# The transposed chunk inverse of the delta stage: VectorE block transposes in place of TensorE products

## The chip, the cores and the metric

One core of one Trainium2 chip. The metric is device time in microseconds for one launch of the whole kernel; the median of three runs stands for it.

## The reference, cut to what matters

One encoder layer: a combined projection, a bidirectional gated DeltaNet and a neighbourhood attention, an output projection, and a mixture of experts. The change lies in the DeltaNet, where a unit lower triangular 64x64 matrix is inverted for every chunk and head (8 chunks, 8 heads, 2 directions).

```python
SEQ, D_MODEL, HEAD_DIM, DN_CHUNK = 512, 1024, 64, 64     # all float32
def gated_delta_rule_chunked(q, k, v, g, beta):
    ...
    decay = jnp.where(incl, jnp.exp(jnp.where(incl, diff, 0.0)), 0.0)
    k_beta = k * beta[..., None]
    m = jnp.where(strict, jnp.einsum("bhnid,bhnjd->bhnij", k_beta, k) * decay, 0.0)
    t_inv = lax.linalg.triangular_solve(m + eye, jnp.broadcast_to(eye, m.shape), left_side=True,
                                        lower=True, unit_diagonal=True)
    u = jnp.einsum("bhnij,bhnje->bhnie", t_inv, v * beta[..., None])
    w = jnp.einsum("bhnij,bhnjd->bhnid", t_inv, k_beta * jnp.exp(g_cum)[..., None])
    ...
    def step(state, xs):
        v_new = u_c - jnp.einsum("bhcd,bhde->bhce", w_c, state)
        ...
```

## The kernel before

The stages run one after another: projection, attention, delta, routing, experts, finish. The delta stage works on two streams (even and odd chunks), each tile 128x512: both directions on the two halves of the partitions, eight heads of 64 columns. A chunk's inverse `u` is built by doubling: blocks of size 2 are made by `first_join`, then five joins double the block size. Each join forms `x = -(M * t)` on TensorE, evicts it by ScalarE, multiplies `x` with `u` on TensorE, and puts the product's new blocks into `u` with a predicated copy on VectorE; `t`, the transposed inverse, is kept beside `u` by a product of its own and a predicated copy of its own in joins 0 to 3. A call of `per_direction` is 16 products of 64x64, which the profile shows as 32 matmul records, since each float32 product has two. The two streams are interleaved in a fixed order on each engine, the odd one three slots behind; four iterations of `steps` handle eight chunks, and each ends with products that pass the state from chunk to chunk.

Of the kernel before, what the change touches and what calls it, by code (L numbers as in the profile page):

```python
# [24 lines left out]
ACT = mybir.ActivationFunctionType  # L25
AX = mybir.AxisListType

P = 128
T = 512
# [7 lines left out]
CH = 64  # L37
# [5 lines left out]
WC = 32  # L43
QB = 48
NG, EG, NE = 4, 8, 32
# [3 lines left out]
LEVELS = 6  # L49
# [12 lines left out]
def constants():  # L62

    i = np.arange(P)
    ci = i % CH
    half = i // CH
    same = half[:, None] == half[None, :]
    fwd = (half == 0)[:, None]
    r, c = ci[:, None], ci[None, :]
    j = np.arange(CH)[None, :]  # L70
    out = {
        "ident": np.eye(P),
        "fold": np.concatenate([np.eye(CH)] * 2),
        "after": same * np.where(fwd, r > c, r < c),
        "upto": same * np.where(fwd, r <= c, r >= c),
        "uptoc": np.where(half[:, None] == 0, r <= j, r >= j),
        "halves": same * 1.0,
    }
    levels, levelst = [], []
    for s in range(LEVELS):  # L80
        b = 2 ** s
        pair = (r // (2 * b)) == (j // (2 * b))

        f = pair & ((j // b) % 2 == 1) & ((r // b) % 2 == 0)
        g = pair & ((j // b) % 2 == 0) & ((r // b) % 2 == 1)
        levels.append(np.where(half[:, None] == 0, f, g))
        if 1 <= s < LEVELS - 1:
            levelst.append(np.where(half[:, None] == 0, g, f))
    out["levels"] = np.stack(levels, 1).reshape(P, LEVELS * CH)
    out["levelst"] = np.stack(levelst, 1).reshape(P, (LEVELS - 2) * CH)  # L90

    q = i % WIN
    masks = []
    for delta, base in ((0, 0), (-8, 16), (-16, 48)):
        col = base + q
        c0 = np.clip(col - WIN // 2, 0, GRID_W - WIN)
        k = base + delta + np.arange(WC)
        ok = (k[None, :] >= c0[:, None]) & (k[None, :] < c0[:, None] + WIN)
        masks.append(np.where(ok, 0.0, NEG))
    out["window"] = np.stack(masks, 1).reshape(P, 3 * WC)  # L100
    out["slots"] = np.broadcast_to(np.arange(T)[None, :], (P, T))
    out["experts"] = np.broadcast_to(np.arange(NE)[None, :], (P, NE))
    out["before"] = (i[:, None] < i[None, :]) * 1.0
    out["ones"] = np.ones((P, P))
    out["tiles"] = np.broadcast_to(np.arange(1, T // SL)[None, :] * SL, (P, T // SL - 1))
    return {k: np.ascontiguousarray(v, dtype=np.float32) for k, v in out.items()}
# [2 lines left out]
CONST = {}  # L109
_at = 0  # L110
for _k, _w in (("ident", P), ("fold", CH), ("after", P), ("upto", P), ("uptoc", CH), ("halves", P),
               ("levels", LEVELS * CH), ("levelst", (LEVELS - 2) * CH), ("window", 3 * WC), ("slots", T), ("experts", NE), 
               ("before", P), ("ones", P), ("tiles", T // SL - 1)):
    CONST[_k] = (_at, _w)
    _at += _w
# [722 lines left out]
JOINS = LEVELS - 1  # L838
# [1 line left out]

INV = 1 + 2 * JOINS
SKEW = 3


# [5 lines left out]
def delta(k):  # L852
# [6 lines left out]
    qkv = k.view(M_QKV, 3 * FC, T)  # L859
    mix = k.view(M_MIX, 2 * FC, T)  # L860
    zT = k.view(M_Z, FC, T)
    ident, uptoc, fold, levels, levelst = (k.const(n) for n in ("ident", "uptoc", "fold", "levels", "levelst"))
    egc, etail, elast = k.misc(STEPS * NH), k.misc(STEPS * NH), k.misc(STEPS * NH)
    g_flat = k.g.rearrange("p s h -> p (s h)")
    beta_flat = k.beta.rearrange("p s h -> p (s h)")
# [1 line left out]
    class Stream:  # L867


        def __init__(self, s):  # L870
            def buf(at, *shape):
                return k.view(s * D_ODD + at, *shape)
            self.tokens = buf(D_TOKENS, 3, FC, 2 * CH)
            self.ma = buf(D_MA, NH, 2, CH)
            (self.u, self.t, self.x, self.kg, self.kt, self.qg, self.qt, self.w, self.v, self.new, self.g, self.beta,
             self.e, self.old) = (buf(at, NH, CH) for at in (
                 D_U, D_T, D_X, D_KG, D_KT, D_QG, D_QT, D_W, D_V, D_NEW, D_G, D_BETA, D_E, D_OLD))
            self.next = k.view((1 - s) * D_ODD + D_OLD, NH, HD)
            self.banks = k.banks[4 * s:4 * s + 4]
            names = ("g", "beta", "tokens", "decay", "score", "exp", "em", "ma", "tok", "v", "kg", "qg", "u0", "t0",  # L880
                     "t0out", "x", "xout", "tt", "tjoin", "uu", "ujoin", "w", "wout", "q", "qout", "new", "newout",
                     "o", "oout", "ds", "scaled", "state")
            self.s = {n: k.sem(f"s_{n}{s}") for n in names}

# [9 lines left out]
    s_turn = k.sem("s_turn")  # L894
    ITS = STEPS // 2

    def flat(ap):
        return ap.rearrange("p a b -> p (a b)")

    def by_head(bank):  # L900
        return bank[:, :].rearrange("p (h j) -> p h j", j=CH)

    with nc.Block() as block:
# [55 lines left out]
        def _(pe):  # L959
# [8 lines left out]
            def per_direction(bank, left, right):  # L968

                for h in range(NH):  # L970
                    for d, rows in enumerate(HALVES):
                        mm = pe.matmul(bank[rows, h * CH:(h + 1) * CH], left[rows, h, :], right(rows, h, d),  # L972
                                       start=True, stop=True)
                return mm

            def of(buf):
                return lambda rows, h, d: buf[rows, h, :]
# [33 lines left out]

            def invert(st, it, n):
                s, b = st.s, st.banks
                if n == 0:
                    pe.wait_ge(s["u0"], it * 2 + 2)
                    per_direction(b[2], st.u, unit).then_inc(s["t0"], 1)
                    return
                j = (n - 1) // 2
                if n % 2:
                    if j == 0:  # L1020
                        pe.wait_ge(s["t0out"], it + 1)
                    else:
                        pe.wait_ge(s["tjoin"], it * (JOINS - 1) + j)
                    per_direction(b[0], st.ma[:, :, 1, :], of(st.t)).then_inc(s["x"], 1)
                    return
                pe.wait_ge(s["xout"], it * JOINS + j + 1)
                if j == 0:
                    pe.wait_ge(s["qg"], it + 1)
                else:
                    pe.wait_ge(s["ujoin"], it * JOINS + j)  # L1030
                if j < JOINS - 1:
                    per_direction(b[2], st.u, of(st.x)).then_inc(s["tt"], 1)
                per_direction(b[1], st.x, of(st.u)).then_inc(s["uu"], 1)

            def weights(st, it):
# [34 lines left out]
            def steps(it, last):  # L1070
                even, odd = streams
                for n in range(INV + SKEW):
                    if n < INV:
                        invert(even, it, n)
# [36 lines left out]
        def _(act):  # L1111
# [29 lines left out]
                act.activation(flat(st.v), st.banks[1][:, :], ACT.Copy).then_inc(st.s["v"], 1)  # L1141

            def invert(st, it, n):
                if n == 0:
                    act.wait_ge(st.s["t0"], it + 1)
                    act.activation(flat(st.t), st.banks[2][:, :], ACT.Copy).then_inc(st.s["t0out"], 1)
                elif n % 2:
                    act.wait_ge(st.s["x"], it * JOINS + (n + 1) // 2)
                    act.activation(flat(st.x), st.banks[0][:, :], ACT.Copy, scale=-1.0).then_inc(st.s["xout"], 1)  # L1149

            def weights(st, it):
# [41 lines left out]
        def _(dve):  # L1193
# [27 lines left out]
            def first_join(n, it):  # L1221
                st = streams[n]
                s = st.s
                dve.wait_ge(s["ma"], it * 2 + 2 + START)
                mask = levels[:, 0:CH].unsqueeze(1).to_broadcast([P, NH, CH])
                dve.scalar_tensor_tensor(st.u, st.ma[:, :, 1, :], -1.0, mask, ALU.mult, ALU.mult).then_inc(s["u0"], 1)
                dve.wait_ge(s["u0"], it * 2 + 1)
                dve.tensor_tensor(st.u, st.u, fold.unsqueeze(1).to_broadcast([P, NH, CH]), ALU.add).then_inc(s["u0"], 1)

            def per_row(e, n, it):  # L1230
                return e[:, bass.ds(it * (2 * NH) + n * NH, NH)].unsqueeze(2).to_broadcast([P, NH, HD])
# [12 lines left out]
            def join(n, it, j):  # L1244
                st = streams[n]
                s = st.s

                def mask(of, at):
                    return of[:, at * CH:(at + 1) * CH].bitcast(U32).unsqueeze(1).to_broadcast([P, NH, CH])

                if j < JOINS - 1:
                    dve.wait_ge(s["tt"], it * (JOINS - 1) + j + 1)
                    dve.sem_inc(s_turn, 1)
                    dve.copy_predicated(st.t, mask(levelst, j), by_head(st.banks[2])).then_inc(s["tjoin"], 1)
                dve.wait_ge(s["uu"], it * JOINS + j + 1)
                dve.sem_inc(s_turn, 1)
                dve.copy_predicated(st.u, mask(levels, j + 1), by_head(st.banks[1])).then_inc(s["ujoin"], 1)

            def state(n, it):
                st = streams[n]  # L1260
# [839 lines left out]
```

## Time and profile before

| | us |
|---|---|
| median of three runs | 1149.07 (1146.99 to 1149.96) |
| the profiled execution, own time | 1141.53 |
| its span in the profile | 1139.6 |
| TensorE busy in the span | 927.7 (81%) |
| VectorE busy in the span | 433.4 (38%) |
| ScalarE busy in the span | 282.4 (25%) |
| GpSimd busy in the span | 179.4 (16%) |

The delta stage lies between about 313 and 507 us of the span (first and last record of its products). The page's shares are means over six stages with different limits, so what counts here is read from a stretch inside the delta stage. PE is TensorE's matmul, PEld its weight load, DVE VectorE, ACT ScalarE, POOL GpSimd. `upper` and `lower` are the two large memory regions of the kernel, `bank` is PSUM.

### The profile page before, as it was taken

The page shows a single profiled execution, that of the slowest core. Times are in us where ns is not written, and L with a number is a line of the kernel's source. Part 1 is how long each engine was busy: PE and PEld are TensorE (multiplying, and loading weights), DVE is VectorE, ACT ScalarE, POOL GpSimd, SP SyncE. Part 2 cuts the span into 40 slices and gives each one's busy share as a digit, 9 for nine tenths or more (in the row PEclk, how much of TensorE's full clock was granted, in tenths as well). Part 3 has the DMA queues.
Part 4 walks back from the last instruction along what each step waited for, and adds up shares of the span by engine and source line. Part 5 has one row for each costly group of instructions (what it writes and reads, how often), then busy time and mean ns, then how long its engine had stood idle before and what let it go on. Part 6 is the DMA issues. An engine that isn't in the chain of part 4 may idle for free. (4 is left out here: it accounts for less than half of the span.)

```text
span 1139.6 us, 31873 instructions
## 1 busy us (share of the span) xinstructions
PE 927.7 (81%) x13600; PEld 606.3 (53%) x13601; DVE 433.4 (38%) x802; ACT 282.4 (25%) x544; POOL 179.4 (16%) x149
## 2 busy tenths in 40 slices
PE   3599999977799999989966997599898677696930
PEld 0477776554488989984433553254454333353410
DVE  1689923887555564631643111011111101011105
ACT  3222221125622222230221321122222111121203
POOL 0333433232121040000001000000000000000014
PEclk9899999988899999999997998899898988898875
DMA  9845546100410000009157799999999999999945
GB/s 346 291 145 183 191 148 221 57 0 1 80 41 3 4 4 4 4 18 407 58 221 266 270 406 406 408 407 406 405 405 406 408 408 405 407 407 406 405 162 196
DMA packets 88333, 268.32 MB, mean 235 GB/s; under 512 B 13568, under 2 KB 13824, under 8 KB 88000
## 3 DMA queue, kind: packets, MB, share of 16 engines
q1 hardware_dynamic: 80480, 256.86, 58.9%
q0 software_dynamic: 7776, 10.30, 2.7%
q8 instruction: 65, 1.06, 0.4%
q14 instruction: 12, 0.10, 0.0%
HBM read 258.93 MB, written 8.14 MB: 234 GB/s over the span
## 5 line engine op out<-in xcount | busy, mean ns | idle before, releaser
L1842 PE MATMUL bank<-upper 128*32 128x256 f32 x2048 | 139.8, 434 | 60.9 <-DMA upper<-in_w_up 57.7
L381 PE MATMUL bank<-parts 128*128 128x512 f32 x672 | 160.2, 397 | 9.2 <-ACT upper L476 9.2
L381 PEld LDWEIGHTS bank<-parts 128*128 128x128 f32 x672 | 126.3, 190 | 42.3 <-ACT upper L476 9.4
L1842 PEld LDWEIGHTS bank<-upper 128*32 128x32 f32 x2048 | 73.3, 124 | 125.3 <-issue 86.6
L1891 POOL DMA_DIRECT2D rows<-upper x46 | 32.0, 695 | 467.1 <-issue 255.8
L1825 PE MATMUL bank<-upper 128*32 128x256 f32 x1504 | 101.1, 387 | 5.2 <-DVE upper L1931 4.5
L355 POOL TENSOR_TENSOR parts<-upper,parts 128x1024 fp32r<-128x1024 f32 x28 | 70.5, 2520 | 149.6 <-DVE parts L546 149.6
L1907 ACT ACTIVATE upper<-bank 128x128 f32<-128x128 f32 x46 | 12.8, 278 | 309.0 <-PE bank L1842 309.0
L1941 DVE TENSOR_TENSOR upper<-upper,bank 128x128 f32<-128x128 f32 x46 | 13.2, 288 | 180.1 <-ACT upper L1907 180.1
L972 PE MATMUL bank<-upper 64*64 64x64 f32 x2304 | 77.1, 218 | 3.5 <-ACT upper L1149 2.8
L1842 PE MATMUL bank<-lower,upper 128*32 128x256 f32 x896 | 57.1, 412 | 24.1 <-DMA lower<-in_w_up 18.6
L972 PEld LDWEIGHTS bank<-upper 64*64 64x64 f32 x2304 | 72.0, 135 | 4.4 <-ACT upper L1149 3.3
L1859 PE MATMUL bank<-lower,upper 128*32 128x256 f32 x1056 | 71.0, 384 | 0.0
L972 PE MATMUL bank<-lower 64*64 64x64 f32 x2048 | 69.1, 219 | 0.9 <-issue 0.8
L1944 DVE COPY upper<-bank 128x256 f32<-128x256 f32 x46 | 19.6, 425 | 132.0 <-PE bank L1832 132.0
L972 PEld LDWEIGHTS bank<-lower 64*64 64x64 f32 x2048 | 64.5, 135 | 2.7 <-issue 1.7
L1825 PEld LDWEIGHTS bank<-upper 128*32 128x32 f32 x1504 | 44.5, 111 | 36.3 <-DVE upper L1931 4.8
L595 DVE SCALAR_TENSOR_TENSOR upper<-upper 128x512 f32<-128x512 f32 x48 | 60.2, 1255 | 1.7
L1489 PE MATMUL bank<-upper 128*128 128x512 f32 x128 | 57.7, 609 | 2.0 <-PEq L166 2.0
L1907 ACT ACT_TABLE_LOAD x46 | 59.0, 1283 | 0.8
L1842 PEld LDWEIGHTS bank<-lower,upper 128*32 128x32 f32 x896 | 30.5, 119 | 49.9 <-issue 33.0
L368 PE MATMUL bank<-upper 128*32 128x512 f32 x192 | 26.8, 690 | 21.6 <-DMA upper<-in_w_ada 21.6
(293 smaller groups left out, 1092.7 us busy)
## 6 DMA issues: line engine op xcount, KB each, us to landing
lower<-in_w_down SPq DMA_DIRECT2D x22, 2048.0 KB, 25.0
upper<-in_w_up SPq DMA_DIRECT2D x21, 2048.0 KB, 24.6
upper<-in_w_gate SPq DMA_DIRECT2D x21, 2048.0 KB, 23.7
upper<-in_w_ada SPq DMA_DIRECT2D x12, 2048.0 KB, 12.2
lower<-in_w_gate SPq DMA_DIRECT2D x11, 2048.0 KB, 24.2
lower<-in_w_up SPq DMA_DIRECT2D x11, 2048.0 KB, 25.1
upper<-in_w_down SPq DMA_DIRECT2D x10, 2048.0 KB, 24.8
upper<-in_w_in SPq DMA_DIRECT2D x7, 2048.0 KB, 11.9
```

The source lines that it names most:

```text
L355: pool.tensor_tensor(w_low[f % 4], weights_of(f), w_high[f % 4], ALU.subtract).then_inc(k.s_split, 1)
L368: mm = pe.matmul(psA[a % 2][32 * j:32 * (j + 1), :], condpad[:, c, :], w[:, c, :], start=(c < 4), stop=(c >= 4))
L381: mm = pe.matmul(out, left, right[:, c, :], start=(c == 0 and i == 0), stop=(c == KC - 1 and i == 2))
L595: ins = dve.scalar_tensor_tensor(dst, src[:, t:t + T], w, dst, ALU.mult, ALU.add)
L972: mm = pe.matmul(bank[rows, h * CH:(h + 1) * CH], left[rows, h, :], right(rows, h, d), start=True, stop=True)
L1489: mm = pe.matmul(psY[t % 2][i][:, :], mixT[:, part * FC + c, t * P:(t + 1) * P], w_out[part][:, c, i * 512:(i + 1) * 512], start=(part == ...
L1825: mm = pe.matmul(psX[strip, 0:XQ], sel[:, t, :], h2[:, t, q * XQ:(q + 1) * XQ], start=(t == 0), stop=(t == TT - 1))
L1842: mm = pe.matmul(psGU[strip, 0:2 * HQ], xT[:, c % (XQ // P), c // (XQ // P), :], gate_up[j][:, :, c, q * HQ:(q + 1) * HQ], start=(c == 0), ...
L1859: mm = pe.matmul(psY[strip, 0:XQ], heT[:, c, :], down[j][:, c, q * XQ:(q + 1) * XQ], start=(c == 0), stop=(c == DE // P - 1))
L1891: pool.dma_start(dram["rows"][bass.ds(row, SL), :].rearrange("r (h n) -> h r n", h=NQ), y[:, bass.ds(pool.snap(here, min_val=0, max_val=XQ ...
L1907: act.activation(silu, psGU[:, 0:HQ], ACT.Silu).then_inc(s_silu, 1)
L1944: dve.tensor_copy(xT.rearrange("p a b c -> p (a b c)"), psXT[:, 0:KC * SL]).then_inc(s_xTout, 1)
```

## The change

The tile `t` is no longer kept by products. After `first_join`, and after each of joins 0 to 3, VectorE transposes `u` in its 32x32 blocks into `t`. The product of `u` with unit matrices and its eviction on ScalarE (slot 0 of `invert`) go, so do the product of `u` with `x` and its predicated copy, and the constants `levelst`. `invert` has 10 slots in place of 11.

```diff
-INV = 1 + 2 * JOINS
+INV = 2 * JOINS
 SKEW = 3
@@ block.tensor
             def invert(st, it, n):
                 s, b = st.s, st.banks
-                if n == 0:
-                    pe.wait_ge(s["u0"], it * 2 + 2)
-                    per_direction(b[2], st.u, unit).then_inc(s["t0"], 1)
-                    return
-                j = (n - 1) // 2
-                if n % 2:
-                    if j == 0:
-                        pe.wait_ge(s["t0out"], it + 1)
-                    else:
-                        pe.wait_ge(s["tjoin"], it * (JOINS - 1) + j)
+                j = n // 2
+                if n % 2 == 0:
+                    pe.wait_ge(s["turned"], it * JOINS + j + 1)
                     per_direction(b[0], st.ma[:, :, 1, :], of(st.t)).then_inc(s["x"], 1)
                     return
                 pe.wait_ge(s["xout"], it * JOINS + j + 1)
 ...
-                if j < JOINS - 1:
-                    per_direction(b[2], st.u, of(st.x)).then_inc(s["tt"], 1)
                 per_direction(b[1], st.x, of(st.u)).then_inc(s["uu"], 1)
@@ block.scalar
             def invert(st, it, n):
-                if n == 0:
-                    act.wait_ge(st.s["t0"], it + 1)
-                    act.activation(flat(st.t), st.banks[2][:, :], ACT.Copy).then_inc(st.s["t0out"], 1)
-                elif n % 2:
-                    act.wait_ge(st.s["x"], it * JOINS + (n + 1) // 2)
+                if n % 2 == 0:
+                    act.wait_ge(st.s["x"], it * JOINS + n // 2 + 1)
                     act.activation(flat(st.x), st.banks[0][:, :], ACT.Copy, scale=-1.0).then_inc(st.s["xout"], 1)
@@ block.vector, first_join
                 dve.tensor_tensor(st.u, st.u, fold.unsqueeze(1).to_broadcast([P, NH, CH]), ALU.add).then_inc(s["u0"], 1)
+                dve.wait_ge(s["u0"], it * 2 + 2)
+                dve.transpose(flat(st.t), flat(st.u)).then_inc(s["turned"], 1)
@@ block.vector, join
-                if j < JOINS - 1:
-                    dve.wait_ge(s["tt"], it * (JOINS - 1) + j + 1)
-                    dve.sem_inc(s_turn, 1)
-                    dve.copy_predicated(st.t, mask(levelst, j), by_head(st.banks[2])).then_inc(s["tjoin"], 1)
                 dve.wait_ge(s["uu"], it * JOINS + j + 1)
                 dve.sem_inc(s_turn, 1)
                 dve.copy_predicated(st.u, mask(levels, j + 1), by_head(st.banks[1])).then_inc(s["ujoin"], 1)
+                if j < JOINS - 1:
+                    dve.wait_ge(s["ujoin"], it * JOINS + j + 1)
+                    dve.transpose(flat(st.t), flat(st.u)).then_inc(s["turned"], 1)
```

## Rows read from the trace of the kernel before

**Rows 1.** Busy time of each engine in one stretch inside the delta stage.

```profile
core 0: us, PE busy (x) PEld busy (x) DVE busy (x) ACT busy (x) POOL busy (x), PEclk, DMA share, GB/s
410.00:460.00 50.00, 48.70 (x1514) 45.54 (x1510) 28.66 (x45) 13.32 (x23) 13.03 (x11) 1.00 0.02 4
```

**Rows 2.** Timeline, one join: start us, length us, engine, line, operation, idle before.

```profile
436.34 1.02 PEld L972 LDWEIGHTS bank<-upper 64*64 64x64 f32 x32
...
437.54 0.60 ACT L1149 ACTIVATE upper<-bank 128x512 f32<-128x512 f32 x1 [4.07 <-PE bank L972]
438.21 1.95 PEld L972 LDWEIGHTS bank<-upper 64*64 64x64 f32 x64
...
439.52 0.74 DVE L1254 COPY_PREDICATED upper<-upper,bank 128x512 f32<-128x512 uint32 x1 [2.07 <-PE bank L972]
```

**Rows 3.** Timeline, one iteration's first join and start of its state products.

```profile
411.38 0.69 DVE L1228 TENSOR_TENSOR lower<-lower,upper 128x512 f32<-128x512 f32 x1
...
421.24 1.01 PEld L972 LDWEIGHTS bank<-lower 64*64 64x64 f32 x32 [0.16 <-DVE lower L1254]
...
448.45 1.66 PEld L1050 LDWEIGHTS bank<-lower 64*64 64x64 f32 x54
```

More of the change, by code:

```diff
@@ L78, in constants @@
     }
-    levels, levelst = [], []
+    levels = []
     for s in range(LEVELS):
@@ L86, in constants @@
         levels.append(np.where(half[:, None] == 0, f, g))
-        if 1 <= s < LEVELS - 1:
-            levelst.append(np.where(half[:, None] == 0, g, f))
     out["levels"] = np.stack(levels, 1).reshape(P, LEVELS * CH)
-    out["levelst"] = np.stack(levelst, 1).reshape(P, (LEVELS - 2) * CH)
     q = i % WIN
@@ L111 @@
 for _k, _w in (("ident", P), ("fold", CH), ("after", P), ("upto", P), ("uptoc", CH), ("halves", P),
-               ("levels", LEVELS * CH), ("levelst", (LEVELS - 2) * CH), ("window", 3 * WC), ("slots", T), ("experts", NE),
+               ("levels", LEVELS * CH), ("window", 3 * WC), ("slots", T), ("experts", NE),
                ("before", P), ("ones", P), ("tiles", T // SL - 1)):
@@ L861, in delta @@
     zT = k.view(M_Z, FC, T)
-    ident, uptoc, fold, levels, levelst = (k.const(n) for n in ("ident", "uptoc", "fold", "levels", "levelst"))
+    ident, uptoc, fold, levels = (k.const(n) for n in ("ident", "uptoc", "fold", "levels"))
     egc, etail, elast = k.misc(STEPS * NH), k.misc(STEPS * NH), k.misc(STEPS * NH)
@@ L879, in __init__ @@
             self.banks = k.banks[4 * s:4 * s + 4]
-            names = ("g", "beta", "tokens", "decay", "score", "exp", "em", "ma", "tok", "v", "kg", "qg", "u0", "t0",
-                     "t0out", "x", "xout", "tt", "tjoin", "uu", "ujoin", "w", "wout", "q", "qout", "new", "newout",
+            names = ("g", "beta", "tokens", "decay", "score", "exp", "em", "ma", "tok", "v", "kg", "qg", "u0", "turned",
+                     "x", "xout", "uu", "ujoin", "w", "wout", "q", "qout", "new", "newout",
                      "o", "oout", "ds", "scaled", "state")
```

## Prediction

> In the delta stage TensorE bounds the kernel: it is busy for 48.70 of 50 us at a granted clock of 1.00, VectorE for 28.66 [rows 1]. A pair of 64x64 calls takes 1.87 us (436.34 to 438.21), so one call is 0.93 us [rows 2]. The change removes five calls per chunk, ten per iteration: 9.3 us of TensorE work per iteration, 37 us in all.
>
> I do not expect that gain, because the transpose enters the dependent chain and VectorE works in order. VectorE's 128x512 passes take 0.69 to 0.74 us; I take 0.65 to 0.7 us for a transpose, an estimate from these rows [rows 2, 3]. A product call reaches VectorE 1.31 us after its first weight load, 0.38 after its last [rows 2]. Per doubling of both streams the period becomes two calls (1.87) + 0.38 + two copies with their transposes (2.8) + 0.1 of gaps, about 5.2 us, against six calls or 5.6 now. So the three or four full levels give only about 0.4 us each. Against that, the even stream's second x product waits for two more transposes (about 1 us later than 421.24), the keys' multiplications stand on VectorE ahead of a join that TensorE now waits for (about 1.3 us), and in the tail the odd stream is alone with its chain. Following the order of the engines from 421.24 to 448.45, I reach about 449.6 for the state products, where they start at 448.45 [rows 3]. About 1.1 us per iteration, four iterations: +4.4 us, passed to the end, since routing and experts follow the stage.
>
> The strongest way to the other side is a shorter transpose: about ten lie on the path of an iteration, so at 0.4 us each they would save 4 x 10 x 0.27 us, and the time would be 1142.5 us. A transpose of over 1 us would cost 13 us or more instead. A lower granted clock, with TensorE waiting more often, is a smaller risk.
>
> I predict 1153.5 us, range 1144 to 1167; chances: faster 0.22, same 0.26, slower 0.52.

## The result, and the profile after

The changed kernel took 1152.84 us (median of 8 runs, 1151.36 to 1156.49) against 1147.58 us for the kernel before (8 runs, 1146.35 to 1149.96): a ratio of 1.0047 with a 95% interval of 1.0031 to 1.0063, so 0.3 to 0.6% slower. The forecast was 1153.5 us, range 1144 to 1167. The profiled execution of the changed kernel took 1156.49 us (span 1154.9), the slowest of its eight, and that of the kernel before 1141.53 us, faster than all its other runs; the 15 us between the two profiles are therefore not the effect of the change alone, and second profiles of both kernels were taken below.

The same stretch of the delta stage as in [rows 1], in the changed kernel (busy time of each engine, granted clock):

```profile
core 0: us, PE busy (x) PEld busy (x) DVE busy (x) ACT busy (x) POOL busy (x), PEclk, DMA share, GB/s
410.00:460.00 50.00, 40.75 (x1084) 36.65 (x1082) 28.55 (x43) 10.76 (x18) 13.92 (x12) 0.90 0.01 3
```

TensorE is no longer full (40.75 us of 50, 48.70 before), VectorE does as much as before, and the granted clock is 0.90 where it was 1.00. The new operation in the groups of instructions of the changed kernel, inside the delta stage (count, busy us, mean ns, idle before):

```profile
L1241 DVE COPY_PREDICATED upper<-upper,bank 128x512 f32<-128x512 uint32 x20 | 14.7, 733 | 55.5 <-PE bank L970 55.5
...
L1244 DVE STREAM_TRANSPOSE upper<-upper 128x512 f32<-128x512 f32 x16 | 11.4, 712 | 0.6
```

One transpose takes 0.71 us, as long as the copy that it replaces in number (0.73 us). The copies on the transposed inverse are gone and as many transposes have come, plus one per chunk after the first join. The waits of the changed kernel between 305 and 515 us, nearly the whole stage, show what is new (engine, what it waited for, us in total, times, longest):

```profile
PEld bank L970 <- DVE lower L1244: 15.6, 15, 2.4
...
PEld bank L970 <- DVE upper L1244: 14.1, 16, 0.9
```

TensorE's weight loads now wait 29.7 us for transposes. In the kernel before, over the same 305 to 515 us, their waits for the copies that keep the transposed inverse came to 0.5 us:

```profile
PEld bank L972 <- DVE lower L1254: 0.5, 3, 0.2
```

And this is the timeline of the changed kernel around the even stream's second x product, which answers to the 421.24 of [rows 3]:

```profile
426.68 0.71 DVE L1216 STREAM_TRANSPOSE upper<-upper 128x512 f32<-128x512 f32 x1
...
427.32 0.69 DVE L1241 COPY_PREDICATED lower<-upper,bank 128x512 f32<-128x512 uint32 x1
428.04 0.71 DVE L1244 STREAM_TRANSPOSE lower<-lower 128x512 f32<-128x512 f32 x1
...
428.81 1.78 PEld L970 LDWEIGHTS bank<-lower 64*64 64x64 f32 x32 [2.32 <-DVE lower L1244]
```

The weight loads wait 2.32 us until VectorE has done the odd stream's first transpose, the even stream's copy and its transpose, one after another. And the weight loads of the call that follows take 1.78 us, where those of the same call take 1.01 us in [rows 3]: after this wait TensorE works at half its clock, 1.2 in place of 2.4 GHz. For this very stretch the busy view of the changed kernel has:

```profile
420.00:428.80 8.80, 5.54 (x106) 4.13 (x101) 8.22 (x14) 1.79 (x3) 4.88 (x6) 0.97 0.01 2
428.80:435.00 6.20, 5.49 (x96) 5.27 (x96) 3.08 (x5) 0.60 (x1) 6.13 (x5) 0.50 0.01 3
```

Ahead of the fall TensorE was busy for 5.54 of 8.80 us, in pieces between waits; behind it the granted clock is 0.50. The Trainium skill, "TensorE: Matmul & The Clock Gate", Part 1, says that the clock knows only two levels, half and full, set by how busy the array has been; with granted clocks of 1.00 and 0.50, and 1.01 and 1.78 us for the same call, the traces of the two kernels agree.

### The profile page after: what moved, and what is told of

It reads as the page before. It is cut to its first block and busy times, and to the rows that moved or that the text cites. A ratio compares the mean times of both kernels' runs of the same rounds, so it can differ in the third digit from the quotient of the medians.

```text
span 1154.9 us, 29272 instructions
## 1 busy us (share of the span) xinstructions
PE 910.2 (79%) x12320; PEld 583.7 (51%) x12321; DVE 436.2 (38%) x810; ACT 277.7 (24%) x536; POOL 178.9 (15%) x149
## 5 line engine op out<-in xcount | busy, mean ns | idle before, releaser
L970 PE MATMUL bank<-lower 64*64 64x64 f32 x1536 | 63.4, 241 | 18.5 <-DVE lower L1244 13.2
L970 PE MATMUL bank<-upper 64*64 64x64 f32 x1664 | 63.5, 231 | 15.3 <-DVE upper L1244 11.9
L970 PEld LDWEIGHTS bank<-lower 64*64 64x64 f32 x1536 | 57.8, 155 | 22.2 <-DVE lower L1244 15.6
L970 PEld LDWEIGHTS bank<-upper 64*64 64x64 f32 x1664 | 58.0, 146 | 18.4 <-DVE upper L1244 14.1
L1925 DVE TENSOR_TENSOR upper<-upper 128x128 f32 x46 | 13.5, 293 | 83.0 <-issue 83.0
```

What stands on the lines that cost most here:

```text
L1925: dve.tensor_tensor(sel, places, place, ALU.is_equal).then_inc(s_sel, 1)
```

## The experiments

All but one are built on the changed kernel or repeat it; the other repeats the kernel before. An iteration is read from the timeline as the time from one start of the even stream's state products to the next; three such iterations lie in the stage (the work ahead of the first is left aside).

**Idle work for TensorE at every wait.** Edit:

```diff
+            def fill(bank, heads):
+                for h in range(heads):
+                    for d, rows in enumerate(HALVES):
+                        one = unit(rows, h, d)
+                        pe.matmul(bank[rows, h % NH * CH:(h % NH + 1) * CH], one, one, start=True, stop=True)
...
                 if n % 2 == 0:
+                    if j:
+                        fill(b[2], 2 * NH if j == 1 and st is streams[0] else NH // 2)
                     pe.wait_ge(s["turned"], it * JOINS + j + 1)
```

> The changed kernel plus idle work for TensorE: ahead of the x product of joins 1 to 4 of each stream it multiplies unit matrices into a free bank, for 0.47 us (for 1.87 us ahead of the even stream's second x product), while it would wait for VectorE. Nothing reads the result. In the profile of the changed kernel the granted clock falls to half for some product calls in each iteration (1.8 us in place of 0.93 us), six of them in the iteration that starts at 406 us. Theory A (the chain through VectorE alone costs the time, the clock is a side effect of its waits that costs nothing): the time stays at 1153 us or rises by up to 4 us, since the filling lies partly in the way. Theory B (a good part of the loss is the granted clock): the clock of the stage goes back to 1.00, an iteration of 52.97 us (state products to state products) shrinks to about 50.3 us, and the kernel gains 6 to 10 us, to 1143 to 1147 us.

Measured: 1150.13 us, ratio 1.0021 (0.9996 to 1.0046). The iterations took 50.81, 50.19 and 49.74 us at a granted clock of 1.00, with no slow call in any. Busy view of this kernel over the first two of them:

```profile
351.00:402.00 51.00, 45.07 (x1370) 41.08 (x1367) 29.49 (x45) 11.95 (x20) 7.71 (x8) 1.00 0.01 3
402.00:452.00 50.00, 44.67 (x1358) 40.72 (x1354) 29.14 (x44) 11.95 (x20) 13.92 (x12) 1.00 0.02 4
```

So the clock is a cost of its own in the stage, and it comes back with the idle work. The iteration came out as expected; the gain of the whole kernel (2.7 us between the medians, with intervals that overlap) is less than the 6 to 10 us expected. The mean granted clock of a whole execution bears on this too, as every execution has one: 0.900 to 0.915 in the 14 executions of the changed kernel, 0.916 to 0.924 in the ten with idle work (which itself adds TensorE work at full clock), 0.911 to 0.921 in 36 of the kernel before. That an iteration at full clock still takes 50.2 us, and not 49.0, speaks for the chain, though the idle work may itself lie partly in the way.

**The odd stream's keys later.** Their two multiplications on VectorE move from behind the odd stream's first join to behind the even stream's last one.

```diff
                 join(0, it, 1)
                 join(1, it, 0)
-                keys(1, it)
                 for j in range(2, JOINS):
                     join(0, it, j)
+                    if j == JOINS - 1:
+                        keys(1, it)
                     join(1, it, j - 1)
```

> The changed kernel with the two multiplications of the odd stream's keys (1.25 us on VectorE) moved from behind the odd stream's first join to behind the even stream's last one, where VectorE waits 2.6 us for TensorE. Theory A (VectorE's fixed order delays the transposes that TensorE waits for): the even stream's fourth x product starts about 1.2 us earlier, 4 to 5 us less in all, 1148 us. Theory B (loss by clock alone): within 1 us of the changed kernel, unless the clock moves with the waits.

Measured: 1148.41 us, ratio 1.0027 (1.0012 to 1.0042), 4.4 us below the median of the changed kernel. Iterations: 50.80, 49.74, 50.33 us. Timeline of this kernel, the even stream's third and fourth x products:

```profile
430.64 1.01 PEld L970 LDWEIGHTS bank<-lower 64*64 64x64 f32 x32 [0.36 <-DVE lower L1244]
...
434.29 0.69 DVE L1241 COPY_PREDICATED lower<-upper,bank 128x512 f32<-128x512 uint32 x1
...
435.02 0.71 DVE L1244 STREAM_TRANSPOSE lower<-lower 128x512 f32<-128x512 f32 x1
...
435.78 1.01 PEld L970 LDWEIGHTS bank<-lower 64*64 64x64 f32 x32 [0.35 <-DVE lower L1244]
```

They are 5.14 us apart (430.64 to 435.78). With the keys in their old place they are 6.33 us apart at full clock (431.43 to 437.76, second profile of the changed kernel, below). VectorE's fixed order costs 1.2 us per iteration here, as theory A had it. A better clock is not the reason: all three iterations still have slow calls, the iteration of 49.74 us has a granted clock of 0.97, and the mean granted clock of the ten executions is 0.909 (0.904 to 0.912), as in the 14 of the changed kernel (0.909).

**No transposes.** The x products read `u`, the first as soon as `u` is there; both `dve.transpose` are left out. So this kernel computes another inverse, and the routing behind it may differ; only the iterations of the delta stage are compared.

```diff
-                    pe.wait_ge(s["turned"], it * JOINS + j + 1)
-                    per_direction(b[0], st.ma[:, :, 1, :], of(st.t)).then_inc(s["x"], 1)
+                    if j == 0:
+                        pe.wait_ge(s["u0"], it * 2 + 2)
+                    else:
+                        pe.wait_ge(s["ujoin"], it * JOINS + j)
+                    per_direction(b[0], st.ma[:, :, 1, :], of(st.u)).then_inc(s["x"], 1)
```

> The changed kernel without its transposes: the x products read u where they read the transposed inverse, so the values of the inverse are others and the routing behind it may take another number of tiles. Only the length of an iteration of the delta stage counts. It has the five calls per chunk less of the changed kernel, and no transpose in the chain. Theory A (the transposes eat what the calls give): about ten transposes of 0.71 us leave the path, an iteration falls from 52.97 us to 40 to 43 us, well below the 49.04 us of before. Theory B (the products' own chain over ScalarE and VectorE is long enough to eat the gain without the transposes): 47 us or more.

Measured: 1127.33 us in its one execution, with iterations of 43.47, 43.58 and 43.07 us. The starts of the even stream's state products around the second iteration, and the busy view over it:

```profile
392.29 1.95 PEld L1042 LDWEIGHTS bank<-lower 64*64 64x64 f32 x64
...
435.87 1.95 PEld L1042 LDWEIGHTS bank<-lower 64*64 64x64 f32 x64
```

```profile
392.00:436.00 44.00, 40.10 (x1202) 36.23 (x1200) 22.19 (x34) 12.17 (x21) 14.00 (x12) 1.00 0.02 4
```

The clock is full. Five calls per chunk less shorten an iteration by 5.5 us, where their own time is 9.3 us: some 3.9 us of it are not gained even without transposes, since TensorE then waits for ScalarE and VectorE (1.36 us at the longest). The iteration is a little longer than the 40 to 43 us of theory A, and far from the 47 us of theory B.

**The kernel before, once more.** No edit.

> The kernel before, once more, for a second profile. Its profiled execution took 1141.53 us against a median of 1147.58 us, while that of the changed kernel took 1156.49 us against 1152.84 us. Theory A (the change costs the delta stage about 1 us per iteration, as forecast, and the rest of the 15 us between the profiles is chance of the clock): the delta stage of before is again 49.0 us per iteration or up to 1 us more, and where this execution is longer it is longer outside that stage. Theory B (before also loses clock in its delta stage in most executions): iterations of 50 us or more here.

Measured: 1147.25 us, iterations of 49.39, 49.02 and 48.91 us, the last two at a granted clock of 1.00. The first profile has 49.01, 49.04 and 48.91. The extra time of this execution lies ahead of the iterations (the first state products start at 353.33 us, not 350.40, behind a stretch with a granted clock of 0.92) and behind the stage. This is theory A.

**The changed kernel, once more.** No edit.

> The changed kernel once more, beside the kernel before on the same chip. In the first profile an iteration took 52.0 to 53.0 us at a granted clock of 0.90 to 0.93, where the kernel before took 49.0 us at 1.00. Theory A (the chain over VectorE costs about 1.2 us per iteration, 4.7 us in all, and the fall of the clock adds up to 2.8 us to an iteration, in every execution, since the wait of 2.3 us ahead of the even stream's second x product is in every iteration): product calls of 1.8 us right behind that wait again in each iteration, iterations of 51 us or more, median 4 to 10 us above the one of before. Theory B (the low clock was chance of that execution): iterations of about 50.2 us at a clock near 1.00.

Measured: 1153.54 us, ratio 1.0068 (1.0042 to 1.0095). Iterations: 51.99, 50.11, 51.56 us. Busy view of this execution:

```profile
352.00:404.00 52.00, 42.41 (x1188) 38.31 (x1186) 29.32 (x44) 11.95 (x20) 7.71 (x8) 0.93 0.01 3
404.00:454.00 50.00, 39.67 (x1184) 35.66 (x1181) 29.30 (x44) 11.87 (x20) 13.92 (x12) 1.00 0.01 3
454.00:505.00 51.00, 41.85 (x1168) 37.75 (x1165) 28.21 (x44) 11.44 (x20) 0.00 (x0) 0.93 0.01 3
```

The middle iteration ran at full clock throughout: it gives the price of the chain alone, 50.11 us (404.04 to 454.15) against 49.04 us in the kernel before (399.41 to 448.45, first profile). The timeline of that iteration shows the waits without the clock:

```profile
404.04 1.95 PEld L1039 LDWEIGHTS bank<-lower 64*64 64x64 f32 x64
...
426.75 1.01 PEld L970 LDWEIGHTS bank<-lower 64*64 64x64 f32 x32 [2.32 <-DVE lower L1244]
...
431.43 1.01 PEld L970 LDWEIGHTS bank<-lower 64*64 64x64 f32 x32 [0.89 <-DVE lower L1244]
...
435.08 1.25 DVE L1225 TENSOR_TENSOR upper<-bank,upper 128x512 f32<-128x512 f32 x2
...
436.25 0.71 DVE L1241 COPY_PREDICATED lower<-upper,bank 128x512 f32<-128x512 uint32 x1
...
437.76 1.01 PEld L970 LDWEIGHTS bank<-lower 64*64 64x64 f32 x32 [1.54 <-DVE lower L1244]
...
442.90 1.01 PEld L970 LDWEIGHTS bank<-lower 64*64 64x64 f32 x32 [0.35 <-DVE lower L1244]
...
454.15 1.95 PEld L1039 LDWEIGHTS bank<-lower 64*64 64x64 f32 x64
```

The four rows of L970 are the even stream's second to fifth x products; ahead of the fourth, VectorE works on the keys (435.08) before it comes to the copy (436.25). In the kernel before, with the second x product at 421.24 and the next state products at 448.45 [rows 3], the others are:

```profile
399.41 1.95 PEld L1050 LDWEIGHTS bank<-lower 64*64 64x64 f32 x64
...
425.90 1.02 PEld L972 LDWEIGHTS bank<-lower 64*64 64x64 f32 x32
...
431.68 1.01 PEld L972 LDWEIGHTS bank<-lower 64*64 64x64 f32 x32
...
437.27 1.02 PEld L972 LDWEIGHTS bank<-lower 64*64 64x64 f32 x32
```

The fall of the clock comes in most iterations, but, against the expectation, not in each: the same wait of 2.32 us left the clock alone here.

**Idle work at the longest wait only.** As in the first experiment, with the idle work of 1.94 us ahead of the even stream's second x product alone:

```diff
                 if n % 2 == 0:
+                    if j == 1 and st is streams[0]:
+                        for h in range(2 * NH):
+                            for d, rows in enumerate(HALVES):
+                                one = unit(rows, h, d)
+                                pe.matmul(b[2][rows, h % NH * CH:(h % NH + 1) * CH], one, one, start=True, stop=True)
                     pe.wait_ge(s["turned"], it * JOINS + j + 1)
```

> The changed kernel with idle work at one place only: while TensorE waits 2.3 us for VectorE ahead of the even stream's second x product, it multiplies unit matrices into a free bank for 1.9 us. All other waits (0.4 to 1.5 us each) stay. Theory A (that one wait brings the clock down, and the slow calls behind it lengthen the later waits): the granted clock is near 1.00 through each iteration, an iteration takes 50.0 to 50.3 us as it did with idle work at every wait, and the kernel comes out 2 to 8 us faster than the changed one and 2 to 5 us slower than the one before. Theory B (the clock follows the lower number of calls as a whole): product calls of 1.8 us elsewhere in the iterations, 51 us or more.

Measured: 1150.79 us, ratio 1.0039 (1.0024 to 1.0054). Iterations: 50.48, 51.50, 50.91 us. Timeline of this kernel, the same place and the even stream's fourth x product:

```profile
429.20 1.01 PEld L970 LDWEIGHTS bank<-lower 64*64 64x64 f32 x32 [0.23 <-DVE lower L1249]
...
440.22 1.56 PEld L970 LDWEIGHTS bank<-lower 64*64 64x64 f32 x32 [1.54 <-DVE lower L1249]
...
441.65 1.84 PEld L970 LDWEIGHTS bank<-upper 64*64 64x64 f32 x32
```

Theory A fell in part: the slow calls behind the filled wait are gone, but two of the three iterations have slow calls behind the next long wait, the one of 1.54 us. The fall of the clock is not tied to one wait.

## Why the prediction was right, and what it left out

**Main cause.** Five product calls per chunk left TensorE, and the transposes that took their place lie in the chain that TensorE waits for. At full clock an iteration of two chunks took 49.04 us before and 50.11 us after. With the same calls removed and the transposes left out it took 43.58 us. So the removed calls are worth 5.46 us and the transposes cost 6.53 us, a loss of 1.07 us per iteration. Over four iterations that is 4.3 us (an estimate: only the last three can be measured), of the 5.3 us by which the whole kernel became slower. On top of this comes the granted clock, which falls to half for some calls in five of the six profiled iterations of the changed kernel, where TensorE now waits, and in none of the six of the kernel before.

**The calls removed: 9.3 us of TensorE work per iteration, not expected to be gained in full.** Right. Even without transposes only 5.46 us came back.

**The transpose at 0.65 to 0.7 us, an estimate from VectorE's other passes.** It measured 0.71 us. The Trainium skill, "Vector Engine (DVE) Microarchitecture Reference", section 3.8, has the 32x32 transpose sustain one element per cycle per lane; that it lasts as long as other passes over 512 elements (0.69 to 0.73 us) agrees. About ten were said to lie on the path of an iteration: 6.53 us over 0.71 us is 9.2, a quotient and not a count from the trace. The rival of a transpose of 0.4 us is excluded by the 0.71 us; its sum (1153.5 less 4 x 10 x 0.27 us) gives 1142.7 and not the 1142.5 us that was written.

**The period of a doubling of both streams at 5.2 us in place of 5.6, so three or four levels that gain 0.4 us each.** Right as a sum, uneven in its parts. At full clock the periods between the even stream's second, third, fourth and fifth x products are 4.68, 6.33 and 5.14 us, against 4.66, 5.78 and 5.59 us in the kernel before. With the 1.19 us of the keys (below) taken from the second, they gain 1.07 us together where 1.2 to 1.6 us were forecast: nothing in the first, 0.64 and 0.45 us in the others. The two streams' copies and transposes queue on one VectorE: even with the product of one stream ready, its copy waits behind the other's copy and transpose.

**The even stream's second x product about 1 us later, since it waits for two more transposes, and 1.3 us for the keys' multiplications, which stand on VectorE ahead of a join.** Right in both, a little high. In the iteration at full clock the even stream's second x product starts 22.71 us after the state products before it, against 21.83 us in the kernel before: 0.9 us later. Two x products with the keys' multiplications between them were 6.33 us apart and without them 5.14 us. The kernel with these multiplications moved to an idle place of VectorE took 1148.41 us, 4.4 us less than the changed kernel, at the same mean granted clock (0.909); against the kernel before that is a ratio of 1.0027 (1.0012 to 1.0042).

**The sum, 1.1 us per iteration and 4.4 us in all.** At full clock, 1.07 us: 0.88 up to the second x product, 1.19 for the keys, 1.07 gained in the periods, and 0.07 from the fifth x product to the state products (11.25 against 11.18 us).

**The step that missed: a lower granted clock was named as a smaller risk and given no time.** It is a regular part of the cost. Five of the six profiled iterations of the changed kernel had calls whose weight loads took 1.8 us in place of 1.0. Six iterations took 51.78 us on average, 1.67 us above the one that had none. With idle products for TensorE at every wait the granted clock of the iterations stayed at 1.00 and they took 50.81, 50.19 and 49.74 us. Nor is it only a matter of the profiled executions: the mean granted clock was 0.900 to 0.915 in the 14 executions of the changed kernel (0.909 on average), and 0.911 to 0.921 in 36 of the kernel before (0.917). In the first profile of the changed kernel (51.99, 52.97 and 52.05 us) the three iterations are 10.0 us longer than those of the first profile of the kernel before (49.01, 49.04 and 48.91), three times what the chain alone explains (3.2 us).

That the total still came out as forecast, +5.3 us in the first comparison (interval +3.6 to +7.2) and 1.0068 (1.0042 to 1.0095) in the second, is in part luck. The forecast of 1153.5 us also came close to the measured 1152.84 because the 4.4 us were added to a median of three executions, 1149.07 us, where that of eight was 1147.58. Of each kernel there is a profiled execution close to its median: 1147.25 us before (span 1145.3) and 1153.23 us after (span 1151.6), on two chips. Between them the three iterations differ by 6.3 us (147.3 and 153.7), of which 3.3 us are clock (153.66 - 3 x 50.11). The part ahead of the first state products was 1.3 us shorter in the changed kernel's; both had slow calls there (granted clock 0.92 in each over the last 42 or 43 us of it), so the clock alone does not explain this. The rest of the kernel behind the stage's last state products was 1.2 us longer. Why these two shares came out so, and how much of them is chance, can't be told from two executions.

**What stays open.** How much of the whole kernel's time the clock takes: idle work at every wait gave 1150.13 us (0.9996 to 1.0046), idle work at the longest wait alone 1150.79 us (1.0024 to 1.0054), both below the changed kernel (1.0031 to 1.0063 and 1.0042 to 1.0095), but the intervals overlap. That the clock returned in the iterations, and that they became shorter with it, is shown; the gain in the median is only likely. Which wait sets the fall off is not settled either: behind the same wait of 2.32 us it came in some iterations and in one not, and with that wait filled it came behind one of 1.54 us.

## What to carry to other kernels

Work taken off the busiest engine is worth only as much as the dependent chain beneath it allows: follow one stream's round through every engine, and then ask which engine serves both streams in order, since there a short operation counts twice. Moving an operation from an engine that overlaps it to one that stands in the chain can cost more than the removed work gives, even where the second engine is idle for four tenths of the time, as VectorE was here (busy for 28.66 of 50 us). A TensorE that was full and begins to wait may lose its clock besides, as here in five of six iterations, so a forecast that opens gaps needs a term for it.

## What the runs showed of the hardware

A 32x32-block transpose of a 128x512 float32 tile from SBUF to SBUF takes 0.71 us on VectorE, beside 0.69 us for a two-input pass and 0.73 us for a predicated copy from PSUM of the same shape. The granted clock fell to half behind a wait of 2.32 us, at the end of a stretch in which TensorE was busy for 5.54 of 8.80 us, and came back while TensorE was busy for 5.49 of 6.20 us (weight loads of a call take 1.78 to 1.83 us from 428.81 on, 1.01 us at 435.13); in another execution of the same program it stayed full through an iteration with 39.67 us of 50 busy and the same waits. In the kernel without transposes, with waits of up to 1.36 us and 40.10 us of 44 busy, it did not fall in any of the three iterations.
